# A hybrid attention layer's kernel: one power and one spread of the roots, x times root ahead of the adaLN copy, and the last root on ScalarE

## The chip, the cores and the metric

The kernel runs on 8 cores of one Trainium2 chip, one program with different data on each. The metric is the device time of one execution in microseconds, which is that of the slowest core. The kernel before took 171.55 us, the median of 3 runs from 171.21 to 171.92.

## What is computed

One decoder layer over 512 tokens of width 1024, in float32. Only its beginning and its end matter here; two groups of attention heads lie between them.

```python
shift, scale, gate = jnp.split(jax.nn.silu(c) @ w_ada + b_ada, 3, axis=-1)
h = rms_norm(x, g_pre) * (1.0 + scale[:, None, :]) + shift[:, None, :]
proj = h @ w_in
...
y = jnp.concatenate([y_fox, y_nsa], axis=-1) @ w_out
return x + gate[:, None, :] * rms_norm(y, g_post)
```

`rms_norm` divides each token by the root of its mean square plus 1e-6. `shift` and `scale` come from a vector c of 1024 numbers times a matrix w_ada (adaLN).

## The kernel before, in words

Each core owns 64 of the 512 tokens for everything that is per query, but computes the keys and values of all 512 tokens itself. The model width is cut into eight pieces of 128, indexed c or k. x comes transposed: `xT[:, c, :]` has 128 model columns on the partitions and the 512 tokens along the free axis. SyncE issues nearly all loads in one long list, `UNITS`, into eleven slots of `raw`. The list begins with two halves of the adaLN weights and one piece of input weights ("w6") for each c.

All matmuls that need float32 accuracy are done as three: a value is split into a rounded part (`w_hi`, `h_hi`, by ScalarE as a rule) and the rest (`w_lo` by GpSimd, line 343; `h_lo` by VectorE, line 607).

No scheduler orders the work; the order on each engine is that of its block of code, and semaphores tie the blocks together. The beginning, which the change touches, runs like this:

- **Mean squares.** ScalarE and VectorE square the pieces of x as they land, TensorE adds them over the model width with a matrix of ones, and VectorE takes the diagonal of four 32-column pieces (line 578, four times) into `var[:, m]`, m = 0 to 3. Each has one token per partition, 128 tokens per column.
- **Roots.** GpSimd raises `var` to the power -0.5 (line 336), in two instructions of two columns each. TensorE spreads each column over all partitions (`spread_roots`, line 904), one matmul a column, into `RSTD_BANK`. The first two are spread between the two halves of the first adaLN product, the last two behind the second half.
- **adaLN.** `ada_half` (line 913) multiplies silu(c) by half of the 1024 rows of w_ada, for 128 columns of shift and of scale. It needs its half of the weights landed. When both halves are done (`ada_ready`), VectorE copies the sums out of PSUM (`ada_copy`, line 573), TensorE transposes them (`columns`, line 932), and VectorE adds the pieces and forms `shift` and `amul` (`modulation`, lines 590 to 594).
- **h.** For c = 0 VectorE multiplies `xT` by the roots straight out of PSUM (line 612). Then h = xT * amul + shift is made twice: as `h_hi`, for c = 0 tokens 0 to 255 by ScalarE (line 396) and 256 to 511 by VectorE (line 602), and as `h32` by VectorE (line 604), from which `h_lo` comes (line 607). For c > 0 ScalarE makes the whole `h_hi`.
- **First projection.** TensorE waits for both parts of `h_hi` and for `w_hi`, then runs six matmuls (line 992). While it works on piece c, the adaLN product, copy and columns of piece c + 1 are put between its matmuls (lines 913, 932 among 996 and 1001). VectorE goes in the order modulation(c), cut_h(c), normalise(c + 1) (line 585: xT times the root for the next piece), ada_copy(c + 1). GpSimd makes `w_lo(0)` as soon as `h_hi` is complete.

At the end, ScalarE squares the two halves of the output with a running sum (line 542), TensorE adds the sums over the pairs of partitions (lines 1374, 1376), VectorE divides by 1024 and adds epsilon (line 877), GpSimd takes the power -0.5 (line 368), and VectorE multiplies and adds the residual (line 881). SyncE then stores the 128 x 512 result.

Of the kernel before, what the change touches and what calls it, by code (L numbers as in the profile page):

```python
# [24 lines left out]
P = 128  # L25
SEQ = 512
# [73 lines left out]
def core_program(nc, d):  # L100

    with ExitStack() as ctx:
# [57 lines left out]
        rinv = sb("rinv", [P, NI])  # L160
        ssq = sb("ssq", [P, 3])
        rstd_o = sb("rstd_o", [P, 1])
        mhalf = sb("mhalf", [P, NT + 1])
        rows = sb("rows", [P, 2, 512])
        xres = sb("xres", [P, 512])
# [35 lines left out]
        with ExitStack() as ffs:  # L201
# [42 lines left out]
        y_done, yT_ready, yT_done, o_ready = (sem(n) for n in ("y_done", "yT_ready", "yT_done", "o_ready"))  # L244
        osq_done, osum_ready, ovar_done, orstd_done, omul_done, o_done, stored = (sem(n) for n in (
            "osq_done", "osum_ready", "ovar_done", "orstd_done", "omul_done", "o_done", "stored"))
        dve_own = sem("dve_own")
# [78 lines left out]
        def _(pool):  # L326
# [4 lines left out]
            pool.memset(hid[:, :, :], 0.0).then_inc(fills_done, 1)  # L331
            pool.memset(hsum[:, :], 0.0).then_inc(fills_done, 1)
            pool.wait_ge(fills_done, 2)
            for m in (0, 2):
                pool.wait_ge(var_done, m + 2)
                pool.tensor_tensor(rstd_col[:, m:m + 2], var[:, m:m + 2], mhalf[:, m:m + 2], ALU.pow).then_inc(root_done, 1)

# [12 lines left out]

            pool.wait_ge(h_hi_done, 2)
            for n in range(7):
# [12 lines left out]
            for n in range(KD + 4, len(SPLIT)):  # L365
                low(n)
            pool.wait_ge(ovar_done, 1)
            pool.tensor_tensor(rstd_o[:, :], ssq[:, 2:3], mhalf[:, 0:1], ALU.pow).then_inc(orstd_done, 1)  # L368


        @block.scalar
        def _(act):
# [17 lines left out]
            for c in range(KD):  # L390
                high(c)
                act.wait_ge(xn_done, c + 1)
                act.wait_ge(mod_done, 2 * c + 2)

                n = SEQ // 2 if c == 0 else SEQ
                act.activation(h_hi[:, c, 0:n], xT[:, c, 0:n], ACT.Identity, bias=shift[:, c:c + 1], scale=amul[:, c:c + 1])\  # L396
                   .then_inc(h_hi_done, 1)
                if c == 0:
                    act.activation(rstd[:, :], RSTD_BANK[:, :], ACT.Copy).then_inc(rstd_done, 1)
                if c == 5:  # L400
                    act.wait_ge(xo_in, 16)
                    act.activation(sq_odd[:, 0, :].rearrange("p (k t) -> p k t", k=KD), x_own[:, :, :], ACT.Square)\
                       .then_inc(osq_own, 1)
# [44 lines left out]

            act.wait_ge(fills_done, 6)
            act.wait_ge(q_used, KD)  # L450
# [53 lines left out]
            for s in range(NI + 1):  # L504
# [30 lines left out]
                if s == N_NSA + 2:  # L535
                    yT_copy(0)
                    yT_copy(1)
            for n in range(2, NPAIR):
                yT_copy(n)
            for half in range(2):  # L540
                act.wait_ge(o_ready, half + 1)
                act.activation(o_sb[:, 256 * half:256 * half + 256], OUT_BANK[half][:, 0:256], ACT.Square,
                               accum_out=ssq[:, half:half + 1]).then_inc(osq_done, 1)


        @block.vector
        def _(dve):
# [49 lines left out]
            def cut_h(c):  # L597
                dve.wait_ge(mod_done, 2 * c + 2)
                dve.wait_ge(xn_done, c + 1)
                if c == 0:  # L600
                    n = SEQ // 2
                    dve.tensor_scalar(h_hi[:, 0, n:SEQ], xT[:, 0, n:SEQ], amul[:, 0:1], shift[:, 0:1], ALU.mult, ALU.add)\
                       .then_inc(h_hi_done, 1)
                dve.tensor_scalar(h32[:, :], xT[:, c, :], amul[:, c:c + 1], shift[:, c:c + 1], ALU.mult, ALU.add).then_inc(h32_done, 1)
                dve.wait_ge(h32_done, c + 1)
                dve.wait_ge(h_hi_done, c + 2)
                dve.tensor_tensor(h_lo[:, c, :], h32[:, :], h_hi[:, c, :].bitcast(F32), ALU.subtract).then_inc(h_cut, 1)


            ada_copy(0)  # L610
            dve.wait_ge(rstd_ready, 1)
            dve.tensor_tensor(xT[:, 0, :], xT[:, 0, :], RSTD_BANK[:, :], ALU.mult).then_inc(xn_done, 1)
            for c in range(KD):
                modulation(c)
# [257 lines left out]
            for half in range(2):  # L872
                c = slice(256 * half, 256 * half + 256)
                dve.wait_ge(osq_done, half + 1)
                dve.tensor_tensor(o_sb[:, c], OUT_BANK[half][:, 0:256], gg[:, c], ALU.mult).then_inc(omul_done, 1)
            dve.wait_ge(osum_ready, 1)
            dve.tensor_scalar(ssq[:, 2:3], bank[5][:, 0:1], 1.0 / DM, EPS, ALU.mult, ALU.add).then_inc(ovar_done, 1)  # L877
            dve.wait_ge(orstd_done, 1)
# [7 lines left out]
        def _(pe):  # L886
# [67 lines left out]
            def own_spread():  # L954

                pe.wait_ge(root_done, 3)
                pe.wait_ge(mod_done, 16)
# [19 lines left out]
            pe.wait_ge(root_done, 1)  # L977
            spread_roots(range(2))
            ada_half(0, 1).then_inc(ada_ready, 1)
            pe.wait_ge(root_done, 2)  # L980
            spread_roots(range(2, NT)).then_inc(rstd_ready, 1)
            columns(0)
# [3 lines left out]
            for c in range(2):  # L986
                pe.wait_ge(hi_done, c + 1)
                pe.wait_ge(h_hi_done, c + 2)
                for i in range(6):
# [494 lines left out]
```

## Time and profile before

The profiled execution took 171.75 us in all; 0.20 us above the median of the runs. All times below are of its trace unless they say "median". A start is counted from the core's first instruction.

| what | us |
|---|---|
| median of 3 runs | 171.55 (171.21 to 171.92) |
| profiled execution, whole | 171.75 |
| its span on the slowest core, core 2 | 169.8 |
| spans of the other cores | 167.9 to 169.7 |
| TensorE busy in the span | 160.6 (95%) |
| VectorE busy | 90.9 (54%) |
| ScalarE busy | 65.1 (38%) |
| GpSimd busy | 49.9 (29%) |
| mean granted TensorE clock, core 2 | 0.999 |

How to read rows. A row of the timeline gives start, length, engine, line, operation, `out<-in` with shapes, and in brackets how long the engine had been idle before it and what ended that. PE is TensorE's matmul, PEld its weight load, DVE VectorE, ACT ScalarE, POOL GpSimd. A float32 matmul appears as two, so that "x4" of line 904 is two matmuls of the code.

### The profile page before, as it was taken

Reading aid. Unit: us, or ns where it says so; the run is one execution under the profiler, and the core shown is the slowest. Engines: PE = TensorE matmul, PEld = TensorE weight load, DVE = VectorE, ACT = ScalarE, POOL = GpSimd, SP = SyncE. Lnnn points to the kernel's source line nnn. Section 1 sums busy time; section 2 is a strip of 40 time slices with the busy share of each in tenths; the row PEclk is TensorE's granted clock in tenths of the full one; section 3 lists DMA queues with packets and bytes.
Section 4 is the critical chain, followed back from the end, with each engine's and each line's share of the span. In section 5 each row is a group of like instructions: output and inputs, shape, how many; then the busy total and the mean of one; then the engine's idle time right before and its main releaser. Section 6 shows DMA issues by size and latency. Waiting matters only on the chain.

```text
span 169.8 us, 3188 instructions; the slowest of 8 cores (167.9 to 169.8 us)
## 1 busy us (share of the span) xinstructions
PE 160.6 (95%) x1239; PEld 116.1 (68%) x1239; DVE 90.9 (54%) x189; ACT 65.1 (38%) x129; POOL 49.9 (29%) x44
## 2 busy tenths in 40 slices
PE   6986899999999999999999999999999999999990
PEld 6963566666866785378899887777787866556650
DVE  0232685775366459976940044995884376106322
ACT  3140413333223138725140252469836243135120
POOL 3003160444340503899943050333343000000001
PEclk9999999999999999999999999999999999999999
DMA  5899999999999999899968295044952979995001
GB/s 85 219 274 310 340 306 309 327 326 317 285 309 324 319 313 301 215 267 305 367 186 253 59 300 151 0 125 127 308 168 90 269 248 340 302 340 231 4 0 64
DMA packets 15135, 39.83 MB, mean 235 GB/s; under 512 B 3088, under 2 KB 3600, under 8 KB 15120
## 3 DMA queue, kind: packets, MB, share of 16 engines
q1 hardware_dynamic: 14832, 39.51, 75.2%
q8 instruction: 10, 0.16, 0.5%
q10 hardware_dynamic: 288, 0.11, 0.4%
q14 instruction: 5, 0.04, 0.1%
HBM read 39.35 MB, written 0.26 MB: 233 GB/s over the span
## 4 chain that ended last, share of the span: by engine, by line
PE 63%; issue 22%; DMA 7%; SPq 2%; ACT 1%; DVE 1%; POOL 1%; POOLq 0%; ACTq 0%
PE bank L889 14%; PE bank L891 12%; PE bank L890 12%; DMA raw<-in_ada 7%; PE bank L913 5%; PE bank L1032 4%; PE bank L1081 2%; PE bank L996 2%; SPq L293 2%; PE bank L992 2%; PE bank L1216 2%; PE bank L1001 2%; PE bank L1190 2%; PE bank L1235 1%; PE bank L932 1%
## 5 line engine op out<-in xcount | busy, mean ns | idle before, releaser
L343 POOL TENSOR_TENSOR w_lo<-raw,w_hi 128x768 fp32r<-128x768 f32 (+2 forms) x24 | 37.5, 1570 | 51.3 <-ACT w_hi L388 46.6
L388 ACT ACTIVATE w_hi<-raw 128x768 fp32r<-128x768 f32 (+2 forms) x24 | 16.8, 701 | 18.0 <-DMA raw<-in_w 13.2
L889 PE MATMUL bank<-w_hi,h_hi 128*128 128x264 f32 (+1 forms) x64 | 23.0, 359 | 0.0
L889 PE MATMUL bank<-h_hi,w_hi 128*128 128x512 f32 x52 | 21.7, 416 | 0.0
L890 PE MATMUL bank<-w_lo,h_hi 128*128 128x264 f32 (+1 forms) x64 | 21.6, 337 | 0.0
L891 PE MATMUL bank<-w_hi,h_lo 128*128 128x264 f32 (+1 forms) x64 | 21.5, 337 | 0.0
L891 PE MATMUL bank<-h_hi,w_lo 128*128 128x512 f32 x52 | 20.4, 393 | 0.0
L890 PE MATMUL bank<-h_lo,w_hi 128*128 128x512 f32 x52 | 20.4, 392 | 0.0
L1032 PE MATMUL bank<-raw,h_own 128*64 128x512 f32 x64 | 16.0, 607 | 0.0
L498 ACT ACTIVATE pT<-bank 128x512 f32<-128x512 f32 x12 | 7.1, 595 | 18.1 <-PE bank L1216 18.1
L889 PEld LDWEIGHTS bank<-w_hi,h_hi 128*128 128x128 f32 x64 | 12.0, 188 | 2.6 <-POOL w_lo L343 0.8
L396 ACT ACTIVATE h_hi<-xT,shift,amul 128x512 fp32r<-128x512 f32 (+1 forms) x8 | 6.3, 790 | 18.3 <-DVE amul L594 18.3
L891 PEld LDWEIGHTS bank<-w_hi,h_lo 128*128 128x128 f32 x64 | 12.0, 188 | 1.3
L890 PEld LDWEIGHTS bank<-w_lo,h_hi 128*128 128x128 f32 x64 | 12.1, 189 | 1.0
L939 PE MATMUL bank<-q_bd 128*128 128x128 f32 x70 | 11.2, 321 | 1.6 <-POOL q_bd L329 1.6
L889 PEld LDWEIGHTS bank<-h_hi,w_hi 128*128 128x128 f32 x52 | 9.8, 188 | 3.5 <-issue 2.1
L939 PEld LDWEIGHTS bank<-q_bd 128*128 128x128 f32 x70 | 10.2, 230 | 2.3 <-POOL q_bd L329 1.6
L368 POOL TENSOR_TENSOR rstd_o<-ssq,mhalf 128x1 f32<-128x1 f32 x1 | 0.6, 552 | 36.6 <-DVE ssq L877 36.6
L891 PEld LDWEIGHTS bank<-h_hi,w_lo 128*128 128x128 f32 x52 | 9.8, 188 | 2.2
L890 PEld LDWEIGHTS bank<-h_lo,w_hi 128*128 128x128 f32 x52 | 9.8, 188 | 1.4
L778 DVE SCALAR_TENSOR_TENSOR gacc<-raw,silc,gacc 128x1024 f32<-128x1024 f32 x7 | 10.1, 1442 | 0.1
L913 PE MATMUL bank<-raw,silc 128*32 128x256 f32 x128 | 8.9, 386 | 1.2 <-DMA raw<-in_ada 1.1
(205 smaller groups left out, 258.6 us busy)
## 6 DMA issues: line engine op xcount, KB each, us to landing
raw<-in_ada SPq DMA_DIRECT2D x16, 512.0 KB, 14.1
raw<-in_wq SPq DMA_DIRECT2D x8, 512.0 KB, 12.9
raw<-in_gate SPq DMA_DIRECT2D x8, 512.0 KB, 3.9
raw<-in_wz SPq DMA_DIRECT2D x8, 512.0 KB, 7.8
raw<-in_wo SPq DMA_DIRECT2D x8, 512.0 KB, 10.3
raw<-in_w SPq DMA_DIRECT2D x8, 384.0 KB, 13.3
raw<-in_w2nd SPq DMA_DIRECT2D x8, 260.0 KB, 9.1
raw<-in_fv SPq DMA_DIRECT2D x8, 256.0 KB, 4.5
```

What stands on the lines that cost most here:

```text
L293: sp.dma_start(xT[:, k0:k1, :], d["xT"][:, k0:k1, 0:SEQ]).then_inc(x_in[i], 16)
L343: pool.tensor_tensor(w_lo[:, s, 0:w], raw[:, UNIT[u] % NRAW, 0:w], w_hi[:, s, 0:w].bitcast(F32), ALU.subtract).then_inc(split_done, 1)
L388: act.activation(w_hi[:, n % NSPLIT, 0:w], raw[:, UNIT[u] % NRAW, 0:w], ACT.Copy).then_inc(hi_done, 1)
L396: act.activation(h_hi[:, c, 0:n], xT[:, c, 0:n], ACT.Identity, bias=shift[:, c:c + 1], scale=amul[:, c:c + 1])\
L498: act.activation(pT[:, s % 2, :], PT_BANK[:, :], ACT.Copy).then_inc(pt_copied, 1)
L778: dve.scalar_tensor_tensor(gacc[:, :], src, silc[:, 0, k:k + 1], gacc[:, :], ALU.mult, ALU.add)\
L889: pe.matmul(dst, l_hi, r_hi, start=start, stop=False)
L890: pe.matmul(dst, l_hi, r_lo, start=False, stop=False)
L891: return pe.matmul(dst, l_lo, r_hi, start=False, stop=stop)
L913: last = pe.matmul(ADA_BANK[32 * j:32 * j + 32, 0:2 * P], silc[:, 0, k:k + 1].to_broadcast([P, 32]), w[:, 256 * j:256 * j + 256], start=(h ...
L939: pe.matmul(AWAKE_BANK[:, 0:P], q_bd[:, 0, :], q_bd[:, 0, :], start=True, stop=True)
L1032: last = pe.matmul(dst[HD * h:HD * h + HD, :], h_own[:, k, :], w[:, 512 * h:512 * h + 512], start=(k == 0), stop=(k == KD - 1))
```

## The change

It does four things.

1. GpSimd raises all four columns of `var` to the power in one instruction, once all four are there. TensorE spreads all four in one go, behind adaLN half a and ahead of half b.
2. VectorE multiplies xT by the roots first, then copies the adaLN sums. Before it was the other way round.
3. VectorE makes the whole `h_hi` of piece 0, 512 tokens wide. ScalarE makes none of it.
4. The last root: ScalarE takes a square root with scale 1/1024 and bias epsilon out of PSUM, VectorE its reciprocal. The instructions of VectorE (line 877) and GpSimd (line 368) go. A square root of a constant, whose result nobody reads, is put behind ScalarE's last copy of `pT`.

```diff
@@ gpsimd
+            pool.memset(eps[:, :], EPS).then_inc(fills_done, 1)
             pool.wait_ge(fills_done, 2)
-            for m in (0, 2):
-                pool.wait_ge(var_done, m + 2)
-                pool.tensor_tensor(rstd_col[:, m:m + 2], var[:, m:m + 2], mhalf[:, m:m + 2], ALU.pow).then_inc(root_done, 1)
+            pool.wait_ge(var_done, NT)
+            pool.tensor_tensor(rstd_col[:, 0:NT], var[:, 0:NT], mhalf[:, 0:NT], ALU.pow).then_inc(root_done, 1)
...
-            pool.wait_ge(h_hi_done, 2)
+            pool.wait_ge(h_hi_done, 1)
...
-            pool.wait_ge(ovar_done, 1)
-            pool.tensor_tensor(rstd_o[:, :], ssq[:, 2:3], mhalf[:, 0:1], ALU.pow).then_inc(orstd_done, 1)
@@ scalar
-                n = SEQ // 2 if c == 0 else SEQ
-                act.activation(h_hi[:, c, 0:n], xT[:, c, 0:n], ACT.Identity, bias=shift[:, c:c + 1], scale=amul[:, c:c + 1])\
-                   .then_inc(h_hi_done, 1)
+                if c:
+                    act.activation(h_hi[:, c, :], xT[:, c, :], ACT.Identity, bias=shift[:, c:c + 1], scale=amul[:, c:c + 1])\
+                       .then_inc(h_hi_done, 1)
...
+            act.activation(root_o[:, 1:2], eps[:, :], ACT.Sqrt)
             for n in range(2, NPAIR):
                 yT_copy(n)
...
+            act.wait_ge(osum_ready, 1)
+            act.activation(root_o[:, 0:1], bank[5][:, 0:1], ACT.Sqrt, bias=eps[:, 0:1], scale=1.0 / DM).then_inc(oroot_done, 1)
@@ vector
                 if c == 0:
-                    n = SEQ // 2
-                    dve.tensor_scalar(h_hi[:, 0, n:SEQ], xT[:, 0, n:SEQ], amul[:, 0:1], shift[:, 0:1], ALU.mult, ALU.add)\
-                       .then_inc(h_hi_done, 1)
+                    dve.tensor_scalar(h_hi[:, 0, :], xT[:, 0, :], amul[:, 0:1], shift[:, 0:1], ALU.mult, ALU.add).then_inc(h_hi_done, 1)
...
-            ada_copy(0)
             dve.wait_ge(rstd_ready, 1)
             dve.tensor_tensor(xT[:, 0, :], xT[:, 0, :], RSTD_BANK[:, :], ALU.mult).then_inc(xn_done, 1)
+            ada_copy(0)
...
-            dve.wait_ge(osum_ready, 1)
-            dve.tensor_scalar(ssq[:, 2:3], bank[5][:, 0:1], 1.0 / DM, EPS, ALU.mult, ALU.add).then_inc(ovar_done, 1)
+            dve.wait_ge(oroot_done, 1)
+            dve.reciprocal(rstd_o[:, :], root_o[:, 0:1]).then_inc(orstd_done, 1)
@@ tensor
             ada_half(0, 0)
             pe.wait_ge(root_done, 1)
-            spread_roots(range(2))
+            spread_roots(range(NT)).then_inc(rstd_ready, 1)
             ada_half(0, 1).then_inc(ada_ready, 1)
-            pe.wait_ge(root_done, 2)
-            spread_roots(range(2, NT)).then_inc(rstd_ready, 1)
             columns(0)
```

The other waits on `h_hi_done`, `root_done` and `fills_done` are counted to match.

TensorE before, from the last filler matmuls (line 939) ahead of adaLN half a to the first projection (line 992):

```order
L939 MATMUL bank<-q_bd 128x128
L913 MATMUL bank<-raw,silc 32x256 [waits raw_landed0]
L913 MATMUL bank<-raw,silc 32x256 x3
L904 MATMUL bank<-kon,rstd_col 128x128 [waits root_done]
L904 MATMUL bank<-kon,rstd_col 128x128
L913 MATMUL bank<-raw,silc 32x256 [waits raw_landed1]
L913 MATMUL bank<-raw,silc 32x256 x3
L904 MATMUL bank<-kon,rstd_col 128x128 [waits root_done]
L904 MATMUL bank<-kon,rstd_col 128x128
L932 MATMUL bank<-kon,ada_sb 128x128 [waits ada_copied]
L932 MATMUL bank<-kon,ada_sb 128x128
```

The same stretch now:

```order
L940 MATMUL bank<-q_bd 128x128
L914 MATMUL bank<-raw,silc 32x256 [waits raw_landed0]
L914 MATMUL bank<-raw,silc 32x256 x3
L905 MATMUL bank<-kon,rstd_col 128x128 [waits root_done]
L905 MATMUL bank<-kon,rstd_col 128x128 x3
L914 MATMUL bank<-raw,silc 32x256 [waits raw_landed1]
L914 MATMUL bank<-raw,silc 32x256 x3
L933 MATMUL bank<-kon,ada_sb 128x128 [waits ada_copied]
L933 MATMUL bank<-kon,ada_sb 128x128
```

The two spreads of the last columns moved ahead of half b (`raw_landed1`), so half b now stands behind the whole power.

ScalarE's last instructions now, from the copy of `pT` to the end of the program (before, the table load and both `root_o` rows are missing there, and nothing else):

```order
L498 ACTIVATE pT<-bank 128x512 [waits pv_done,pt_ready]
L538 ACT_TABLE_LOAD
L538 ACTIVATE root_o<-eps 128x1
L502 ACTIVATE yT<-bank 128x128 [waits yT_ready] x2
L543 ACTIVATE o_sb,ssq<-bank 128x256 [waits o_ready] x2
L546 ACTIVATE root_o<-bank,eps 128x1 [waits osum_ready]
```

The table of the square root is loaded ahead of the copies of `yT`, and no further load stands between it and the last root.

## Rows read from the trace of the kernel before

**Rows 1.** The cores view: span and mean granted clock of the slowest core.
```profile
core 2: 169.8 us, clock 0.999
```

**Rows 2.** Timeline, first projection on core 2; on core 1, and that core's last root.
```profile
20.86 1.62 PE L992 MATMUL bank<-h_hi,w_hi 128*128 128x512 f32 x6 [0.77 <-ACT h_hi L396]
...
19.26 1.63 PE L992 MATMUL bank<-h_hi,w_hi 128*128 128x512 f32 x6 [0.77 <-ACT h_hi L396]
...
164.20 0.55 POOL L368 TENSOR_TENSOR rstd_o<-ssq,mhalf 128x1 f32<-128x1 f32 x1 [36.58 <-DVE ssq L877]
```

**Rows 3.** Timeline of core 0, from the mean squares to the first projection.
```profile
15.77 0.08 DVE L578 DVE_READ_ACCUMULATOR2_ANT var<- 128x1 f32 x1
15.78 1.37 POOL L336 TENSOR_TENSOR rstd_col<-var,mhalf 128x2 f32<-128x2 f32 x2 [13.86 <-DVE var L578]
...
16.55 0.52 PEld L904 LDWEIGHTS bank<-kon,rstd_col 128*128 128x128 f32 x4 [0.57 <-POOL rstd_col L336]
...
17.19 0.16 PEld L913 LDWEIGHTS bank<-raw,silc 128*32 128x32 f32 x8
...
18.44 0.44 PE L932 MATMUL bank<-kon,ada_sb 128*128 128x128 f32 x2
18.51 0.69 DVE L612 TENSOR_TENSOR xT<-xT,bank 128x512 f32<-128x512 f32 x1
...
19.11 0.16 DVE L590 TENSOR_REDUCE ada_col<-bank 128x2 f32<-128x8 f32 x1
...
19.74 0.41 DVE L602 TENSOR_SCALAR h_hi<-xT,amul,shift 128x256 fp32r<-128x256 f32 x1
20.07 0.54 DVE L604 TENSOR_SCALAR h<-xT,amul,shift 128x512 f32<-128x512 f32 x1
...
20.88 1.61 PE L992 MATMUL bank<-h_hi,w_hi 128*128 128x512 f32 x6 [1.11 <-ACT h_hi L396]
```

**Rows 4.** Timeline of core 0, during the first projection, to the columns of piece 1.
```profile
20.82 1.84 POOL L343 TENSOR_TENSOR w_lo<-raw,w_hi 128x768 fp32r<-128x768 f32 x1 [3.67 <-ACT h_hi L396]
20.84 2.36 DVE L607 TENSOR_TENSOR h_lo<-h,h_hi 128x512 fp32r<-128x512 f32 x1 [0.23 <-ACT h_hi L396]
...
23.12 0.68 DVE L585 TENSOR_TENSOR xT<-xT,rstd 128x512 f32<-128x512 f32 x1
23.73 0.41 DVE L573 COPY ada_sb<-bank 128x256 f32<-128x256 f32 x1
23.79 1.84 POOL L343 TENSOR_TENSOR w_lo<-raw,w_hi 128x768 fp32r<-128x768 f32 x1 [1.13 <-ACT w_hi L388]
24.23 0.37 PEld L932 LDWEIGHTS bank<-kon,ada_sb 128*128 128x128 f32 x2
```

**Rows 5.** Timeline of core 2, adaLN half b.
```profile
17.50 0.16 PEld L913 LDWEIGHTS bank<-raw,silc 128*32 128x32 f32 x8 [0.27 <-DMA raw<-in_ada]
```

**Rows 6.** Timeline of core 0, a later meeting of VectorE and GpSimd, and a free call.
```profile
86.36 0.48 DVE L706 CAST selm_r<-selm_raw 128x640 fp32r<-128x640 f32 x1
86.42 1.59 POOL L343 TENSOR_TENSOR w_lo<-raw,w_hi 128x520 fp32r<-128x520 f32 x1 [1.77 <-ACT w_hi L388]
...
89.12 1.31 POOL L343 TENSOR_TENSOR w_lo<-raw,w_hi 128x520 fp32r<-128x520 f32 x1 [1.11 <-ACT w_hi L388]
```

**Rows 7.** Groups of ScalarE by line and shape: busy us, mean ns; its table load.
```profile
L523 ACT ACT_TABLE_LOAD x1 | 1.3, 1283 | 0.0
```

**Rows 8.** Timeline of core 2, the end.
```profile
158.90 0.28 ACT L502 ACTIVATE yT<-bank 128x128 f32<-128x128 f32 x1 [2.27 <-PE bank L1300]
...
165.18 0.30 PEld L1376 LDWEIGHTS bank<-ssq,kon 128*128 128x128 f32 x2 [0.35 <-ACT o_sb L542]
...
165.60 0.16 DVE L877 TENSOR_SCALAR ssq<-bank 128x1 f32<-128x1 f32 x1
165.84 0.55 POOL L368 TENSOR_TENSOR rstd_o<-ssq,mhalf 128x1 f32<-128x1 f32 x1 [36.58 <-DVE ssq L877]
166.43 0.75 DVE L881 SCALAR_TENSOR_TENSOR o_sb<-o_sb,rstd_o,xres 128x512 f32<-128x512 f32 x1 [0.67 <-POOL rstd_o L368]
```

More of the change, by code:

```diff
@@ L160, in core_program @@
         rinv = sb("rinv", [P, NI])
-        ssq = sb("ssq", [P, 3])
+        ssq = sb("ssq", [P, 2])
         rstd_o = sb("rstd_o", [P, 1])
         mhalf = sb("mhalf", [P, NT + 1])
+        eps = sb("eps", [P, 1])
+        root_o = sb("root_o", [P, 2])
         rows = sb("rows", [P, 2, 512])
@@ L244, in core_program @@
         y_done, yT_ready, yT_done, o_ready = (sem(n) for n in ("y_done", "yT_ready", "yT_done", "o_ready"))
-        osq_done, osum_ready, ovar_done, orstd_done, omul_done, o_done, stored = (sem(n) for n in (
-            "osq_done", "osum_ready", "ovar_done", "orstd_done", "omul_done", "o_done", "stored"))
+        osq_done, osum_ready, oroot_done, orstd_done, omul_done, o_done, stored = (sem(n) for n in (
+            "osq_done", "osum_ready", "oroot_done", "orstd_done", "omul_done", "o_done", "stored"))
         dve_own = sem("dve_own")
@@ L447, in hid_act @@
                                ACT.Tanh, scale=0.5).then_inc(hid_tanh, 1)
-            act.wait_ge(fills_done, 6)
+            act.wait_ge(fills_done, 7)
             act.wait_ge(q_used, KD)
@@ L600, in cut_h @@
                 if c == 0:
-                    n = SEQ // 2
-                    dve.tensor_scalar(h_hi[:, 0, n:SEQ], xT[:, 0, n:SEQ], amul[:, 0:1], shift[:, 0:1], ALU.mult, ALU.add)\
-                       .then_inc(h_hi_done, 1)
+                    dve.tensor_scalar(h_hi[:, 0, :], xT[:, 0, :], amul[:, 0:1], shift[:, 0:1], ALU.mult, ALU.add).then_inc(h_hi_done, 1)
                 dve.tensor_scalar(h32[:, :], xT[:, c, :], amul[:, c:c + 1], shift[:, c:c + 1], ALU.mult, ALU.add).then_inc(h32_done, 1)
                 dve.wait_ge(h32_done, c + 1)
-                dve.wait_ge(h_hi_done, c + 2)
+                dve.wait_ge(h_hi_done, c + 1)
                 dve.tensor_tensor(h_lo[:, c, :], h32[:, :], h_hi[:, c, :].bitcast(F32), ALU.subtract).then_inc(h_cut, 1)
-            ada_copy(0)
             dve.wait_ge(rstd_ready, 1)
             dve.tensor_tensor(xT[:, 0, :], xT[:, 0, :], RSTD_BANK[:, :], ALU.mult).then_inc(xn_done, 1)
+            ada_copy(0)
             for c in range(KD):
@@ L954, in own_spread @@
             def own_spread():
-                pe.wait_ge(root_done, 3)
+                pe.wait_ge(root_done, 2)
                 pe.wait_ge(mod_done, 16)
@@ L987, in _ @@
                 pe.wait_ge(hi_done, c + 1)
-                pe.wait_ge(h_hi_done, c + 2)
+                pe.wait_ge(h_hi_done, c + 1)
                 for i in range(6):
```

## The prediction, made before the changed kernel was run

> **What bounds the kernel now.** I read the cores view first: the slowest core spans 169.8 us at a granted clock of 0.999 [rows 1], so both levels of TensorE's clock need no thought here, it stays at the upper one, 2.4 GHz. Then the timeline around the first projection and the last root, on two cores that start it 1.6 us apart. Core 2 starts it at 20.86 [rows 2] and its last root at 165.84 [rows 8]; core 1 at 19.26 and 164.20 [rows 2]. From first projection to last root that is 144.98 and 144.94 us. A core that begins 1.6 us late is still 1.6 us late at the end: between these two places no load and no other engine gives anything back. Let T be the start of the first projection. The time is then T of the slowest core, plus a fixed middle, plus the chain of the last root, and the change touches what sets T, the first few microseconds behind T, and that chain.
>
> Two things set T. On core 0 (which starts at 20.88, as late as core 2) it is the chain of the roots: mean squares to 15.85, power, spread, xT times root, coefficients, h_hi [rows 3]. On core 2 it is a load: half b of adaLN waits 0.27 us for its weights, until 17.50 [rows 5]. Which kind of core is the slowest depends on how the loads fall, so I work out both.
>
> **Part 1, roots and adaLN, core 0.** The power now waits for the fourth mean square, done at 15.85 [rows 3]. A result of VectorE reaches GpSimd 0.08 later (165.76 to 165.84 [rows 8]), so it starts at 15.93 instead of 15.78. Its length has no row. Two calls of two columns took 1.37, so 0.69 each [rows 3]; one column took 0.55 [rows 8]. A column more costs 0.14, four cost 0.69 + 2 x 0.14 = 0.97; the bounds are 0.69 (columns are free) and 1.37 (as two calls). I take 0.97, since the two rows differ only in the columns. It ends at 16.90, where the second call ended at 17.15 before: all the roots come 0.25 earlier. The price is elsewhere. TensorE loads the first root 0.08 after the power (16.47 to 16.55), two matmuls hold it 0.64 until half b at 17.19, and two more cost 0.52 [rows 3]. Now: 16.90 + 0.08 + 0.64 + 0.52 = 18.14 for half b, 0.95 later than 17.19. Before, half b ran while GpSimd did the second power; now it stands behind all of it.
>
> From half b to the columns it is 1.25 (17.19 to 18.44), the columns take 0.44, and 0.03 later VectorE may start `ada_col`: 18.14 + 1.25 + 0.47 = 19.86. Before it started at 19.11 and not at 18.91, being queued behind xT times root [rows 3]; the swap of part 2 takes that 0.20 away. In the new order xT times root falls under TensorE's half b and costs nothing, if the roots are spread at 18.14 and the sums are copied near 18.9; so 0.75 is lost net at `ada_col`.
>
> The Trainium skill (GPSIMD Engine Reference, Performance versus the Vector engine) puts GpSimd's two-input elementwise work near 2.6 cycles an element behind a fixed part. By that, two more columns are free and the sum for core 0 is 0.28 lower; the 0.14 per column of the power in the rows speaks against it, and I go by the rows.
>
> **Part 2, h_hi whole on VectorE.** From `ada_col` to h_hi it is 0.63 (19.11 to 19.74). 512 elements of the same operation took 0.54, with float32 output [rows 3]; the rounded output of 256 elements, 0.41, is no sign of a slower rate. TensorE followed a VectorE copy within 0.09 (24.14 to 24.23 [rows 4]). T = 19.86 + 0.63 + 0.54 + 0.09 = 21.12, against 20.88: **+0.24**. So 0.51 of the 0.75 comes back, mostly since ScalarE's half was late on this core.
>
> Core 2: TensorE was free at 17.23, two more matmuls make 17.75 for half b, 0.25 past the landing. T = 17.75 + 1.25 + 0.47 + 0.63 + 0.54 + 0.09 = 20.73, against 20.86: **-0.13**. The roots (part 1) hide in the wait for the load here.
>
> **Part 3, behind T.** GpSimd starts `w_lo` when h_hi is complete, and VectorE's operations then stand: `h_lo` took 2.36 on core 0 and ended 0.54 after GpSimd did (23.20 and 22.66), where a two-input operation of that size takes 0.69 [rows 3, 4]. Before, `h32` was nearly over when GpSimd began. Now h_hi on VectorE is twice as wide, and `h32` starts 0.08 before its end, at 20.95, until 21.49. GpSimd starts at 21.11. Whoever has begun goes on: a call that began 0.06 behind a VectorE cast took 1.59 instead of 1.31, so it needed what they share from 0.14 after its start and got it when the cast ended [rows 6]. So `w_lo` loses 21.49 - 21.25 = 0.24 and ends at 23.19, `h_lo` at 23.73, and the copy of the sums of piece 1, 0.53 behind it as before, runs from 24.26 to 24.67. The columns of piece 1 can start at 24.76; TensorE would be there at 24.23 + 0.24 = 24.47. It had almost no spare time before (copy done 24.14, columns 24.23 [rows 4]), so it now stalls: **+0.29**, on core 2 as well. Behind it the order is unchanged, so this is paid once. Bounds: 0.05 if `w_lo` isn't held up; 0.52 if GpSimd goes first and `h32` ends 0.28 after it (as the larger part of `h_lo` did), with a full 0.69 for `h_lo`.
>
> **Part 4, the last root.** TensorE's sum reached VectorE at 165.60; power and hops made the last operation start at 166.43 [rows 8]. ScalarE's root of one column has no row; a copy of 128 columns out of PSUM took 0.28 [rows 8]. I take that: 165.88, a hop of 0.04 (166.39 to 166.43), the reciprocal at 0.16 as any one-column VectorE operation, another 0.04: 166.12, so **-0.31**. Bounds: -0.43 with 0.16 for the root, -0.04 with 0.55. The table load for the square root, 1.28 [rows 7], and the dummy, 0.28, lie in ScalarE's idle 2.27 ahead of its next copy of yT at 158.90 [rows 8]; without that cover they would cost up to 1.56. The new memset lies in GpSimd's idle time ahead of the power.
>
> **Sum.** Core 0: +0.24 + 0.29 - 0.31 = +0.22. Core 2: -0.13 + 0.29 - 0.31 = -0.15. Both stood level, so core 0 decides: 171.75 + 0.22 = 171.97 for the profiled execution. That one lay 0.20 over the median, so I forecast 171.75. About 0.9 us, 0.5%, is what a measurement of this kernel can tell from no change; so: no difference.
>
> **Rivals.**
> - **xT of piece 1 meets the next w_lo: slower.** On core 0 the multiplication of xT for piece 1 started at 23.12, and GpSimd's next `w_lo` at 23.79 [rows 4]. That GpSimd start hangs on a load and doesn't move. xT does: it starts 0.08 before `h_lo` ends, at 23.65. Both need the shared part about 0.14 after their start, so VectorE wins by 0.14 only. If `h_lo` ends more than that later (if part 3 costs 0.43 or more, or the load comes earlier), xT stands until 25.63, ends at 26.17, the copy at 26.51, the columns at 26.60: a stall of 2.13 instead of 0.29, 171.75 + 1.84 = 173.6. For it: cores that are late by their roots meet an early load. Against: the slowest core may be one like core 2, and a shorter power restores the margin. The Trainium skill (SBUF — State Buffer, Who interferes with whom) has the rule: a VectorE operation with two SBUF inputs, or one using both ports, and a GpSimd operation that reads SBUF exclude each other for a whole instruction, and who issues first goes first. The 2.36 of `h_lo` agrees.
> - **Columns and meeting are cheap: faster, though little.** Power 0.69, part 3 0.05: core 0 at 0.24 - 0.28 + 0.05 - 0.31 = -0.30, core 2 at -0.39; 171.45, and 171.25 if the root too takes 0.16 or the loads are kinder. For it: the first power let TensorE go within 0.77 of its start; against: one column against two.
> - **All bounds high.** Power 1.37 and GpSimd first: 0.24 + 0.40 + 0.52 - 0.31 = +0.85, 172.4.
> - **The edit doesn't do what it says**, a table load between square and root on the end's path, would cost 1.28; the order of ScalarE shows none there, so it has no chance of its own.
>
> **How the numbers follow.** Forecast 0.60, meeting of xT and w_lo 0.20, cheap 0.12, high 0.08. The forecast's own bounds for core 0 are 0.24 - 0.28 + 0.05 - 0.43 = -0.42 and 0.24 + 0.40 + 0.52 - 0.04 = +1.12, so 171.1 to 172.7; that holds most of 0.80. Taking in the meeting gives 171.1 to 173.6. Faster by over 0.5%: 0.02 of the forecast and 0.04 of cheap, 0.06. Slower: the meeting's 0.20, 0.02 of the forecast, 0.04 of high, 0.26. The rest, 0.68, is the same.
>
> **What would show it.** Right: one power near 0.97; half b directly behind four spreads and, on cores that don't wait for weights, about 0.95 later against the mean squares; h_hi 0.54 long; the first `w_lo` some 0.24 longer than 1.84; columns of piece 1 waiting for VectorE's copy; the last operation 0.52 instead of 0.83 behind TensorE's sum; first projection to TensorE's last sum longer by 0.29. Wrong: a `w_lo` of 1.84 with an `h_lo` that ends soon after it, a power of 0.7, or a middle that shrinks, which would mean that something there had waited after all. A line 585 of over 2 us on the slowest core would be the first rival.

## The result, and the profile after

The changed kernel took 172.36 us, the median of 20 runs (170.87 to 175.29), against 171.58 (171.09 to 172.67, 20 runs) for the kernel before, run beside it. The ratio is 1.0035, 95% interval 1.0018 to 1.0051: 0.6 us slower, within the 0.5% that I called no difference, but not nothing. This ratio, like all below, leaves out executions more than 1.5% above the fastest of the same kernel, three of the changed kernel's 20 and the profiled one among them, so it is not the quotient of the two medians (1.0045). The forecast was 171.75.

The profiled execution took 173.81 us, 1.45 above that median, so its slowest core is not typical, and I read it core by core. First the cores view of the changed kernel:

```profile
core 4: 170.3 us, clock 0.994
core 5: 172.0 us, clock 0.990
```

Core 5 is 1.7 us behind the next. Its mean squares ended late, and something in the middle cost it more than most; both are found below by cutting each core's time at four starts: the last read of a mean square (call it S), the first projection (T), the weight load of TensorE's last sum, and the last VectorE operation. From T to the last sum is what I call the middle. In microseconds:

| | before | after |
|---|---|---|
| S to T, core 0 | 5.11 | 5.45 |
| S to T, core 1 and core 5 | 4.77, 4.78 | 5.46, 5.46 |
| S to T, core 2 | 5.98 | 5.46 |
| S to T, all cores | 4.77 to 5.98 | 5.45 to 5.47 |
| T to the last sum, cores 1, 4, 5 | 144.28, 144.77, 144.29 | 145.97, 146.01, 145.99 |
| T to the last sum, the other five | 144.22 to 144.32 | 144.31 to 144.48 |
| last sum to last operation | 1.24 to 1.25 | 0.91 to 0.92 |

**The front.** Timeline of core 0 of the changed kernel, against [rows 3]:

```profile
15.19 0.08 DVE L581 DVE_READ_ACCUMULATOR2_ANT var<- 128x1 f32 x1
15.42 1.03 POOL L338 TENSOR_TENSOR rstd_col<-var,mhalf 128x4 f32<-128x4 f32 x1 [13.46 <-DVE var L581]
...
16.50 1.16 PE L905 MATMUL bank<-kon,rstd_col 128*128 128x128 f32 x8 [0.41 <-POOL rstd_col L338]
17.59 0.16 PEld L914 LDWEIGHTS bank<-raw,silc 128*32 128x32 f32 x8
...
17.77 0.69 DVE L612 TENSOR_TENSOR xT<-xT,bank 128x512 f32<-128x512 f32 x1 [2.50 <-PE bank L905]
18.37 0.42 DVE L576 COPY ada_sb<-bank 128x256 f32<-128x256 f32 x1
...
19.32 0.17 DVE L593 TENSOR_REDUCE ada_col<-bank 128x2 f32<-128x8 f32 x1 [0.53 <-PE bank L933]
...
19.95 0.55 DVE L604 TENSOR_SCALAR h_hi<-xT,amul,shift 128x512 fp32r<-128x512 f32 x1
```

Read it as one chain: the power ends at 16.45, four spreads run from 16.50, half b follows with no idle time in its row at 17.59, and `ada_col` is now released by the columns (idle 0.53 "<-PE bank L933"), no longer queued behind xT times root. From S to half b it is 2.40, where it was 1.42 in [rows 3]. All eight cores show this chain and the same 5.46: in this execution none waits for half b's weights, as core 2 did before [rows 5].

**Behind T.** Two cores of the same execution. First core 6, from the first `w_lo` to the columns of piece 1, against [rows 4]:

```profile
20.47 2.07 POOL L345 TENSOR_TENSOR w_lo<-raw,w_hi 128x768 fp32r<-128x768 f32 x1 [4.13 <-DVE h_hi L604]
...
20.54 1.63 PE L991 MATMUL bank<-h_hi,w_hi 128*128 128x512 f32 x6 [0.47 <-DVE h_hi L604]
20.88 2.21 DVE L608 TENSOR_TENSOR h_lo<-h,h_hi 128x512 fp32r<-128x512 f32 x1
...
23.02 0.68 DVE L588 TENSOR_TENSOR xT<-xT,rstd 128x512 f32<-128x512 f32 x1
...
23.59 1.84 POOL L345 TENSOR_TENSOR w_lo<-raw,w_hi 128x768 fp32r<-128x768 f32 x1 [1.05 <-ACT w_hi L388]
...
24.09 0.20 PEld L933 LDWEIGHTS bank<-kon,ada_sb 128*128 128x128 f32 x2 [0.23 <-DVE ada_sb L576]
24.13 0.40 PE L933 MATMUL bank<-kon,ada_sb 128*128 128x128 f32 x2
```

The first `w_lo` is 0.23 longer than 1.84 and `h_lo` ends at T + 2.55 instead of T + 2.32. But look at the last two rows: the weight load waited 0.23 for VectorE's copy, while the matmul has no idle time, at T + 3.59, and the kernel before had that matmul at 24.46 on core 0, T + 3.58. The delay costs nothing. Now core 4:

```profile
20.11 1.62 PE L991 MATMUL bank<-h_hi,w_hi 128*128 128x512 f32 x6 [0.47 <-DVE h_hi L604]
20.45 2.21 DVE L608 TENSOR_TENSOR h_lo<-h,h_hi 128x512 fp32r<-128x512 f32 x1
...
22.34 2.02 POOL L345 TENSOR_TENSOR w_lo<-raw,w_hi 128x768 fp32r<-128x768 f32 x1 [0.21 <-ACT w_hi L388]
22.59 2.32 DVE L588 TENSOR_TENSOR xT<-xT,rstd 128x512 f32<-128x512 f32 x1
...
25.30 0.44 PE L933 MATMUL bank<-kon,ada_sb 128*128 128x128 f32 x2 [1.44 <-DVE ada_sb L576]
```

Here GpSimd's second `w_lo` began at 22.34, before `h_lo` had ended (22.66). When `h_lo` ended, GpSimd went first; xT of piece 1 stood until `w_lo` was through at 24.36 and took 2.32 instead of 0.68. The columns came at T + 5.19, 1.60 later than on core 6. This is my first rival, the meeting of xT and the next `w_lo`. It happened on cores 1, 4 and 5, and on no other core is this operation longer than 0.68. Core 5, the slowest, is: S at 16.42 + 5.46 + 145.99 + 0.92 = 168.79, the start of its last operation:

```profile
159.35 1.28 ACT L538 ACT_TABLE_LOAD   x1
160.64 0.20 ACT L538 ACTIVATE root_o<-eps 128x1 f32<-128x1 f32 x1
161.59 0.28 ACT L502 ACTIVATE yT<-bank 128x128 f32<-128x128 f32 x1 [0.75 <-PE bank L1299]
...
167.87 0.30 PEld L1375 LDWEIGHTS bank<-ssq,kon 128*128 128x128 f32 x2 [0.35 <-ACT o_sb L543]
...
168.29 0.26 ACT L546 ACTIVATE root_o<-bank,eps 128x1 f32<-128x1 f32 x1 [0.47 <-PE bank L1375]
168.59 0.16 DVE L878 RECIPROCAL rstd_o<-root_o 128x1 f32<-128x1 f32 x1 [0.31 <-ACT root_o L546]
168.79 0.75 DVE L882 SCALAR_TENSOR_TENSOR o_sb<-o_sb,rstd_o,xres 128x512 f32<-128x512 f32 x1
```

**The end.** From the sum's arrival to the last operation it is 0.50, where [rows 8] had 0.83. The table load and the dummy (the square root whose result nobody reads) are over 0.75 before the next copy of yT, which waits for TensorE as before.

### The profile page after: what moved, and what is told of

Its sections match the earlier page's. It is cut to its first block, busy times and chain, and to the rows that moved or that the text cites. A ratio compares the mean times of both kernels' runs of the same rounds, so it can differ in the third digit from the quotient of the medians.

```text
span 172.0 us, 3189 instructions; the slowest of 8 cores (167.8 to 172.0 us)
## 1 busy us (share of the span) xinstructions
PE 161.4 (94%) x1239; PEld 116.9 (68%) x1239; DVE 91.4 (53%) x189; ACT 65.7 (38%) x131; POOL 51.3 (30%) x43
## 4 chain that ended last, share of the span: by engine, by line
PE 86%; DMA 5%; DVE 5%; ACT 1%; issue 1%; POOL 1%; SPq 0%; DVEq 0%; POOLq 0%
PE bank L890 16%; PE bank L891 14%; PE bank L892 14%; PE bank L1031 9%; DMA xT<-in_xT 5%; PE bank L1315 4%; PE bank L1215 4%; PE bank L914 3%; PE bank L1234 3%; PE bank L1080 2%; PE bank L1189 2%; PE bank L940 2%; PE bank L1000 2%; PE bank L945 1%; DVE xT L588 1%; DVE h_lo L608 1%
## 5 line engine op out<-in xcount | busy, mean ns | idle before, releaser
L345 POOL TENSOR_TENSOR w_lo<-raw,w_hi 128x768 fp32r<-128x768 f32 (+2 forms) x24 | 39.7, 1663 | 49.9 <-ACT w_hi L388 45.7
L396 ACT ACTIVATE h_hi<-xT,shift,amul 128x512 fp32r<-128x512 f32 x7 | 5.7, 816 | 26.7 <-DVE amul L597 26.7
L940 PE MATMUL bank<-q_bd 128*128 128x128 f32 x70 | 11.9, 332 | 1.6 <-POOL q_bd L331 1.6
L940 PEld LDWEIGHTS bank<-q_bd 128*128 128x128 f32 x70 | 10.8, 240 | 2.5 <-POOL q_bd L331 1.6
L608 DVE TENSOR_TENSOR h_lo<-h,h_hi 128x512 fp32r<-128x512 f32 x8 | 7.1, 882 | 3.0 <-ACT h_hi L396 3.0
```

Source lines behind the costliest of these rows:

```text
L345: pool.tensor_tensor(w_lo[:, s, 0:w], raw[:, UNIT[u] % NRAW, 0:w], w_hi[:, s, 0:w].bitcast(F32), ALU.subtract).then_inc(split_done, 1)
L940: pe.matmul(AWAKE_BANK[:, 0:P], q_bd[:, 0, :], q_bd[:, 0, :], start=True, stop=True)
```

## The experiments

My theory after the result: the front costs 0.69 on a core that waits for nothing, the last root gives 0.33 back, the stall of 0.29 that I forecast behind T is nothing, and the meeting, 1.6 us on each core that it strikes, makes up the rest. The rival: the meeting is only a matter of that one execution's late core, and the loss lies in the front and in `h_lo` alone.

The first run of each of the next four kernels was on a chip whose cores 0 to 3 had a lower granted clock (0.96 to 0.99) in every execution; there I compare cores 4 to 7 alone, by the span of the slowest of them. Before: 168.80, standard error 0.12.

### The last root alone

```diff
@@ the kernel before, with part 4 of the change and nothing else
+            act.activation(root_o[:, 1:2], eps[:, :], ACT.Sqrt)
...
+            act.activation(root_o[:, 0:1], bank[5][:, 0:1], ACT.Sqrt, bias=eps[:, 0:1], scale=1.0 / DM).then_inc(oroot_done, 1)
```

> The kernel before with the last root on ScalarE alone. Both theories of the slowdown (the meeting of xT for piece 1 with the second w_lo; the front chain, half b behind all the roots) leave this part a gain: the last VectorE operation starts 0.90 to 0.91 us behind the load of TensorE's last sum instead of 1.25, so 0.34 us less, a ratio near 0.998. No operation of line 585 over 0.7 us on any core. If the root were the cause (a table load in a bad place), the ratio would be over 1.000.

> The last root on ScalarE alone, once more: 0.33 us less on every core, ratio 0.998.

Timeline of core 7 in the first of the two runs, the end:

```profile
163.44 0.30 PEld L1380 LDWEIGHTS bank<-ssq,kon 128*128 128x128 f32 x2 [0.35 <-ACT o_sb L544]
...
163.86 0.26 ACT L547 ACTIVATE root_o<-bank,eps 128x1 f32<-128x1 f32 x1 [0.47 <-PE bank L1380]
...
164.35 0.75 DVE L885 SCALAR_TENSOR_TENSOR o_sb<-o_sb,rstd_o,xres 128x512 f32<-128x512 f32 x1
```

0.91 from first to last row. All cores show 0.91 or 0.92, T to the last sum is 144.33 to 144.37 on cores 4 to 7 (144.22 to 144.32 before on all cores but core 4), and no xT is longer than 0.7. Cores 4 to 7: 168.60 (0.06) against 168.80. On a second chip the ratio was 0.9979 (0.9955 to 1.0002), 171.33 against 171.65: 0.36 us faster, as the 0.33 says, with an interval that just holds no change.

### The change with the meeting excluded

```diff
@@ the changed kernel, gpsimd, ahead of the second w_lo
+                if n == 1:
+                    pool.wait_ge(xn_done, 2)
```

> The changed kernel, but GpSimd starts its second w_lo only when xT for piece 1 is normalised. Meeting theory: no xT multiplication over 0.7 us on any core; first projection to the load of TensorE's last sum is 144.3 to 144.5 us on all eight cores, none at 146.0; the ratio to before falls from 1.0035 to about 1.000, and the slow executions above 172.5 go. Front chain theory: the ratio stays at 1.002 to 1.004, since the front is untouched. If the held w_lo is late for TensorE, the middle grows on all cores.

> The changed kernel with the second w_lo held, once more. Working it out from the pieces: first projection 0.69 later on cores that don't wait for weights, middle 0.06 longer, end 0.33 shorter: +0.4 us there, -0.1 to 0 on cores that wait for half b; ratio 1.001 to 1.002, if the meeting was about half of the change's loss. If the meeting was all of it: 1.000 or less. If it was nothing: 1.0035.

GpSimd's second `w_lo` now waits until xT of piece 1 is multiplied; I call this wait the guard. Timeline of core 4 in the first run:

```profile
20.20 1.62 PE L993 MATMUL bank<-h_hi,w_hi 128*128 128x512 f32 x6 [0.47 <-DVE h_hi L606]
...
23.44 1.85 POOL L345 TENSOR_TENSOR w_lo<-raw,w_hi 128x768 fp32r<-128x768 f32 x1 [1.23 <-DVE xT L590]
```

On cores 4 to 7 S to T was 5.46, no xT was longer than 0.68, and T to the last sum was 144.35 to 144.37 with `h_lo` ending at T + 2.56. So the late `h_lo` alone costs nothing. The slowest of those cores took 169.13 (0.16), 0.33 more than before: the front less the last root is 0.69 - 0.33 = 0.36. On the second chip the ratio was 1.0018 (0.9994 to 1.0041). Beside the change's 1.0035 that gives the meeting about half of the loss, though the intervals overlap. One expectation failed: the executions above 172.5 did not go, there were 3 of 12. But in all three the slowest core had a low granted clock (0.968, 0.983, 0.985), and such cores occur in the kernel before as well (3 of its 17 executions on the third chip, at 0.981 to 0.986).

The spans of all executions say more than the ratio. I counted those whose slowest core spanned 170.4 us or more at a granted clock of 0.99 or more: 12 of the changed kernel's 20, 1 of 12 with the guard, and none of the 54 of the kernel before on the second and third chip. The guarded kernel has the same late T, so what it lacks is the meeting. No trace of those executions was kept, so that each of the 12 had the meeting is inferred. The profiled execution, with the meeting seen on its slowest core, is one of the 12 and not in the ratio, so the ratio makes the meeting's share look smaller.

One core of the second run shows that the guard was not complete. Timeline of core 6 there:

```profile
20.55 0.69 DVE L610 TENSOR_TENSOR h_lo<-h,h_hi 128x512 fp32r<-128x512 f32 x1
20.61 2.33 POOL L345 TENSOR_TENSOR w_lo<-raw,w_hi 128x768 fp32r<-128x768 f32 x1 [4.67 <-ACT w_hi L390]
21.16 2.33 DVE L590 TENSOR_TENSOR xT<-xT,rstd 128x512 f32<-128x512 f32 x1
```

`w_hi` was late, so `h_lo` ran free and GpSimd asked while it ran; xT then stood behind the first `w_lo` instead. It was over at 23.49, and T to the last sum was 144.55: it cost 0.2, not 1.6. (Core 0 of this execution has 145.01 without any meeting: TensorE waited 0.56 us there, at 82.82, for `q_lo`, a wait that comes back in the section on the roots alone.)

### The change with the roots as before

```diff
@@ the changed kernel, gpsimd, vector and tensor
+            for m in (0, 2):
+                pool.wait_ge(var_done, m + 2)
+                pool.tensor_tensor(rstd_col[:, m:m + 2], var[:, m:m + 2], mhalf[:, m:m + 2], ALU.pow).then_inc(root_done, 1)
...
+            spread_roots(range(2))
             ada_half(0, 1).then_inc(ada_ready, 1)
+            pe.wait_ge(root_done, 2)
+            spread_roots(range(2, NT)).then_inc(rstd_ready, 1)
```

with `ada_copy(0)` back ahead of xT times root. What stays of the change is the whole `h_hi` on VectorE and the last root on ScalarE.

> The change without its first two parts: two powers, the spreads on both sides of half b, adaLN copy first as before; h_hi whole on VectorE and the last root on ScalarE as in the change. Front chain theory: the first projection starts 4.6 us behind the start of the last mean square's read on cores that don't wait for weights (before 4.77 on core 1; changed 5.46), and the ratio is 0.996 to 0.998. Meeting theory: the same ratio, since with the first projection that much earlier against the loads the second w_lo no longer comes before h_lo is done; so no xT multiplication over 0.7 us. If h_hi on VectorE were what hurts, the ratio would stay over 1.000.

> Roots split and adaLN copy first as before, h_hi whole on VectorE, last root on ScalarE, no hold on the second w_lo; once more. First projection 4.66 us behind the last mean square's read where no load is waited for, last operation 0.91 behind the load of the last sum: 0.4 us less than before, ratio 0.997 to 0.998. If the whole h_hi brings nothing over the last root alone: 0.998. If the meeting still happens: single executions over 172.5.

Timeline of core 1 in the second run, the last mean square, half b and the first projection:

```profile
14.53 0.08 DVE L582 DVE_READ_ACCUMULATOR2_ANT var<- 128x1 f32 x1
...
15.95 0.64 PE L915 MATMUL bank<-raw,silc 128*32 128x256 f32 x8
...
19.19 1.61 PE L994 MATMUL bank<-h_hi,w_hi 128*128 128x512 f32 x6 [0.65 <-DVE h_hi L605]
```

S to T is 4.66, so the whole `h_hi` gives 0.11 by itself (4.77 before), and the roots of the change cost 5.46 - 4.66 = 0.80. Half b starts 1.42 behind S here, 2.40 in the changed kernel. No core had the meeting. One core's middle was long all the same, 145.82 on core 4 of the first run: TensorE waited 1.25 us, until 35.77, for adaLN weights of a later piece. Loads can stretch the middle too, in any of these kernels. Cores 4 to 7 on the first chip: 168.50 (0.15). Beside the kernel before on a third chip: 170.67 against 171.28, ratio **0.9967 (0.9949 to 0.9985)**. Parts 3 and 4 of the change without parts 1 and 2 beat the kernel before by more than the measurement's uncertainty, by 0.6 us; 0.11 + 0.33 = 0.44 of that has a row. This kernel and the changed one never ran side by side.

### The roots alone

```diff
@@ the kernel before, with parts 1 and 2 of the change
+            pool.wait_ge(var_done, NT)
+            pool.tensor_tensor(rstd_col[:, 0:NT], var[:, 0:NT], mhalf[:, 0:NT], ALU.pow).then_inc(root_done, 1)
...
+            spread_roots(range(NT)).then_inc(rstd_ready, 1)
             ada_half(0, 1).then_inc(ada_ready, 1)
```

> Only the first two parts of the change: one power, one spread ahead of half b, xT times root ahead of the copy; h_hi split and the last root as before. Front chain theory: first projection 5.6 us behind the start of the last mean square's read on cores that don't wait for weights, 0.5 to 0.8 later than before, so a ratio of 1.003 to 1.006. Meeting theory: h_lo ends 2.32 behind the first projection here and not 2.56, so the meeting is rarer than in the change, but with the first projection later it still happens on a core now and then; where it does, the middle is 1.6 longer. If the front costs nothing on the slowest core (it waits for a load), the ratio is 1.000.

> Only one power, one spread ahead of half b and xT times root ahead of the copy; once more. First projection 5.57 us behind the last mean square's read on every core (before 4.77 to 5.98), end unchanged at 1.25; meeting on some cores, where the middle is 1.37 longer. Ratio 1.004 to 1.006; if the front chain alone counts, 1.003.

S to T was 5.57 or 5.58 on all cores of both runs, the end 1.25. The meeting came on cores 0, 1 and 6 in the first, on 2 and 6 in the second, though `h_lo` ended at T + 2.32 as before: a later T against the same loads is enough. Timeline of core 2, the slowest of the second run (first projection at 20.86):

```profile
22.88 2.00 POOL L342 TENSOR_TENSOR w_lo<-raw,w_hi 128x768 fp32r<-128x768 f32 x1 [0.24 <-ACT w_hi L387]
23.11 2.31 DVE L584 TENSOR_TENSOR xT<-xT,rstd 128x512 f32<-128x512 f32 x1
...
25.81 0.44 PE L931 MATMUL bank<-kon,ada_sb 128*128 128x128 f32 x2 [1.19 <-DVE ada_sb L572]
```

T to the last sum was 145.64, against 144.2 on cores without it, core 1 apart. Cores 4 to 7 of the first chip: 169.51 (0.19). The ratio in the second run, 1.0124 (1.0081 to 1.0168, 6 runs), is well above the expectation of at most 1.006. Two of the six executions have a slowest core with a granted clock of 0.984 and took 173.78 and 174.38; the other four took 172.50 to 173.22, about 0.9% over the kernel before. A core with the meeting that waits for no load is 0.80 + 1.37 = 2.17 us late here, 1.3%; so the meeting must have fallen on the slowest core more often than I had allowed.

Core 1 of the second run has a middle of 145.36 without the meeting:

```profile
79.92 0.64 ACT L387 ACTIVATE w_hi<-raw 128x520 fp32r<-128x520 f32 x1 [6.14 <-DMA raw<-in_w2nd]
...
83.40 1.97 PE L1078 MATMUL bank<-raw,B 128*62 128x128 f32 x32 [1.00 <-DVE q_lo L677]
```

ScalarE waited for a load and cast it first; `q_hi`, behind it, came at 81.51, VectorE's `q_lo` from that at 82.12, and TensorE had stood 1.00 us for `q_lo`. That is a late load and no meeting, and this core was not the slowest.

### The split roots with the guard

```diff
@@ the kernel of the section on the roots as before, gpsimd
+                if n == 1:
+                    pool.wait_ge(xn_done, 2)
```

> As the run with the roots split as before, h_hi whole on VectorE and the last root on ScalarE, and GpSimd's second w_lo held until xT for piece 1 is normalised. Both theories: first projection 4.66 us behind the last mean square's read on cores that don't wait for weights (before 4.77), last operation 0.91 behind the load of TensorE's last sum (before 1.25), middle 144.35 on every undisturbed core: 0.4 us under the kernel before, ratio 0.996 to 0.998.

171.52 against 171.65, ratio 1.0003 (0.9982 to 1.0024): not the gain expected. S to T was 4.65 or 4.66 where no load was waited for and 0.91 or 0.92 at the end, and the mean span of the eight cores fell by 0.3 (168.66 to 168.35). But the time outside the slowest span was 2.11 in this kernel and 1.92 before, which no row explains. So this run neither confirms nor refutes the gain of the same kernel without the guard, and I count that one, on another chip, as shown once.

### One power, spread behind half b

```diff
@@ the changed kernel with the guard; tensor
             pe.wait_ge(root_done, 1)
+            ada_half(0, 1).then_inc(ada_ready, 1)
             spread_roots(range(NT)).then_inc(rstd_ready, 1)
-            ada_half(0, 1).then_inc(ada_ready, 1)
```

and the adaLN copy first again; in the code half b stands ahead of the wait for the power.

> One power of four columns, and all four spreads behind half b; adaLN copy first; h_hi whole on VectorE, the last root on ScalarE, second w_lo held. Half b runs under the power again. Front chain theory: on cores that don't wait for weights, xT times root starts 2.6 us behind the last mean square's read and the first projection 4.45 behind it (changed kernel 5.46, split roots 4.66); on cores that wait for half b the projection comes 3.7 behind its landing instead of 3.2. So the ratio is 0.995 to 0.999, depending on which cores are slowest. If the power's length and not the place of half b were what costs, the projection would stay over 5 us behind.

Timeline of core 0, from the last mean square to the first projection:

```profile
15.01 0.08 DVE L583 DVE_READ_ACCUMULATOR2_ANT var<- 128x1 f32 x1
...
15.24 1.03 POOL L338 TENSOR_TENSOR rstd_col<-var,mhalf 128x4 f32<-128x4 f32 x1 [13.28 <-DVE var L583]
...
16.05 0.16 PEld L916 LDWEIGHTS bank<-raw,silc 128*32 128x32 f32 x8 [0.83 <-DMA raw<-in_ada]
...
16.61 0.97 PEld L907 LDWEIGHTS bank<-kon,rstd_col 128*128 128x128 f32 x8 [0.41 <-POOL rstd_col L338]
...
19.73 1.63 PE L993 MATMUL bank<-h_hi,w_hi 128*128 128x512 f32 x6 [0.85 <-DVE h_hi L606]
```

S to T is 4.72 where 4.45 was expected. The power was over at 16.27, but half b had waited until 16.05 for its weights, and the spreads behind it began at 16.61 and not at 16.32 (0.05 behind the power, as in the changed kernel); without that 0.29 it would be 4.43. So one power of four columns is harmless once half b doesn't stand behind it: what costs is the place of half b, not the power. The price is on cores whose weights come later. In this execution all eight cores waited for half b, 0.83 to 1.88 us, and S to T reached 5.77, since the four spreads stand behind that wait; with the split roots two of them are done by then. Ratio 0.9988 (0.9975 to 1.0001); the kernel that differs only in that half b and the copy stand behind the spreads had 1.0018 (0.9994 to 1.0041) on the same chip.

### The meeting forced on every core

```diff
@@ the changed kernel, vector, ahead of xT times root for piece 1
+                    if c == 0:
+                        dve.wait_ge(split_done, 2)
```

> The changed kernel, but VectorE waits for the end of the second w_lo before it normalises xT for piece 1, so that the order of the meeting is forced on every core. Meeting theory: on each core the middle is 1.4 us longer or more (145.7 and up; 146.0 where the second w_lo starts right behind the first, more where its load comes later), and the time is 1.5 to 2.5 us over the changed kernel without a meeting, ratio to before 1.009 to 1.016. If the lost time in the changed kernel came from something else on those cores (a late load, the clock), the middle stays at 144.4 here.

VectorE waits for the second `w_lo` before it multiplies xT. 174.8 against 171.28, ratio 1.0209 (1.0179 to 1.0239, four executions; a fifth took 193.35): more than the 1.009 to 1.016 expected. Windows of core 4, then of core 0 (busy time of PE, PEld, DVE, ACT, POOL; granted clock; DMA share; GB/s):

```profile
24.00:26.00 2.00, 0.40 (x3) 0.07 (x2) 1.03 (x2) 0.00 (x0) 0.81 (x1) 1.00 1.00 313
26.00:28.00 2.00, 2.00 (x10) 1.52 (x10) 1.11 (x4) 0.91 (x2) 0.00 (x0) 1.00 0.99 300
```

```profile
22.00:24.00 2.00, 0.74 (x4) 0.25 (x2) 0.19 (x1) 0.00 (x0) 1.78 (x1) 1.00 1.01 299
24.00:26.00 2.00, 1.11 (x6) 0.98 (x7) 1.40 (x6) 0.00 (x0) 0.00 (x0) 0.98 0.98 346
26.00:28.00 2.00, 2.00 (x7) 1.52 (x6) 1.57 (x3) 1.55 (x2) 0.32 (x1) 0.50 1.01 329
28.00:30.00 2.00, 2.00 (x7) 1.37 (x5) 0.27 (x1) 0.00 (x0) 1.96 (x1) 0.66 0.97 339
```

On core 4 TensorE stood 1.60 us at the columns, the clock stayed at 1.00, and T to the last sum was 146.16: the stall and little else. On core 0 it stood 2.15, until 24.89, and from about 26 the granted clock was 0.50, TensorE's lower level of 1.2 GHz, in one window and 0.66 in the next. T to the last sum was 148.18. Of the 3.83 over 144.35, the columns being late (T + 5.89 instead of T + 3.59) explain 2.30, and 1.5 is left; 0.50 and 0.34 missing from two windows of 2 us is 1.7. Five cores show such middles (148.17 to 148.70). Core 2 does not, though it stood 2.23 us, no less than core 0; its middle was 146.79, its window behind the stall this:

```profile
26.00:28.00 2.00, 1.97 (x10) 1.60 (x10) 1.11 (x4) 0.80 (x2) 0.00 (x0) 1.00 0.99 298
```

The other executions agree that the stall and the low clock go together: in the four behind the ratio, 19 of 32 cores have a mean granted clock of 0.990 or less, in the 17 of the kernel before on this chip 3 of 136. But the stall's length alone doesn't decide it. In the profiled execution the expectation was exceeded by the clock, not by the meeting.

## Why the prediction came out as it did

The parts here are numbered as in the prediction's headings: its Part 2 is the whole `h_hi` (part 3 of the change), its Part 3 the time behind T.

- **No difference, 171.75.** The forecast held, at 1.0035, but its sum had errors of opposite sign: the front was too small, and a stall of 0.29 was in it that did not come. That it ended near the measured time is in part luck and no proof of its steps.
- **Parts 1 and 2, +0.24 on core 0: mis-sized, and worked out for the wrong core.** S to T was to rise from 5.11 to 5.35; it rose to 5.45. The power took 1.03, not 0.97, and VectorE's read reached it 0.15 after its end, not 0.08; the four spreads held half b 1.09, not 1.16; from half b to `ada_col` it was 1.73, not 1.72, and h_hi released TensorE after 0.14, not 0.09. The real error is of choice. Core 0 in [rows 3] was held by ScalarE's half of `h_hi` (20.15, where VectorE's began at 19.74); a core held by nothing, as core 1 or 5 (4.77), lost 0.69. I worked out only cores 0 and 2 and left out those of 4.77, since they were not the slowest in that execution. After the change all cores have the same 5.46, so the slowest is the one whose x comes last, and for it 0.69 counts, unless it was held before.
- **Core 2, -0.13: not tested.** S to T went from 5.98 to 5.46, but the two executions differ in their loads: before, half b's weights came 2.62 behind S [rows 5], and in the changed kernel's no core waited for them. How much of the 0.52 is the change's can't be told from this.
- **The swap of xT times root and the copy.** As forecast, xT times root lies under half b (17.77 to 18.46), and `ada_col` is released by the columns.
- **Part 3, the stall of +0.29: this step failed.** The mechanism upstream of it was right: `w_lo` 2.07 for 2.08, `h_lo` at T + 2.55 for 2.61. But I read the spare time off the weight load of the columns (24.23, [rows 4]), which runs ahead of the matmul. The matmul had 0.23 more, and needed it all. The guarded kernel, with `h_lo` late and a middle of 144.35, as in the kernel with the last root alone, shows that the stall is nothing.
- **Part 4, -0.31:** measured -0.33. The root took 0.26 (0.28 taken), the reciprocal 0.16. The table load and dummy were covered. The middle is 0.06 to 0.08 longer in the kernels with this part, from the first of them on, which takes some of it back and which I can't explain.
- **The meeting, chance 0.20: too low.** The mechanism was right, but I tied it to part 3's size, and asked only whether `h_lo` would end later. It is T against the load that decides: GpSimd started its second `w_lo` at T + 2.89 or later before; with T 0.69 later that comes down to about T + 2.20, where `h_lo` (until T + 2.55) still runs. I had moved T by 0.24. It struck 3 of 8 cores in this execution. Its price was 1.64 in the middle, not 2.13, since the `w_lo` that wins began at T + 2.23 rather than T + 2.9, and so ended earlier. The Trainium skill (SBUF — State Buffer, Who interferes with whom) says that a VectorE operation with two SBUF inputs and a GpSimd operation that reads SBUF exclude each other for a whole instruction and that the first to issue goes first. The trace agrees: on core 4 `w_lo` began at 22.34, xT at 22.59, and xT took 2.32.
- **The cheap rival's time.** Its 171.45 is the profiled 171.75 less 0.30; from the median, as the other rivals are worked out, it would be 171.25.
- **The power's length.** Two columns took 0.69 each time and four 1.03, so 0.17 a column. The Trainium skill (GPSIMD Engine Reference, Performance versus the Vector engine) has near 2.6 cycles an element, measured for an add; the estimate that I drew from it, 0.69 for four columns too, did not hold for this operation.

What stays open: the exact share of the meeting in the loss, since the intervals of 1.0035 and 1.0018 overlap and the count of spans (12 of 20 against 1 of 12) comes without traces; how much of the excess of the roots alone (1.0124) is the meeting; the 0.19 us outside the spans of the split kernel with the guard; and the 0.06 to 0.08 by which the middle is longer with the new end.

## What to carry to other kernels

Ask what an instruction stands behind, not only how long it takes: one power of four columns cost at most 0.06 where half b ran beside it, and 0.80 where half b and all it feeds stood behind it. Read spare time on TensorE's matmul row, not on its weight load. When an edit delays an engine's chain against loads that come at their own time, list every pair of operations that was kept apart only by that distance, on the core with the least of it.

## What the hardware showed that I had not expected

- GpSimd got the shared part as soon as the VectorE operation under which it asked had ended: on core 4 of the changed kernel `w_lo` began at 22.34, xT at 22.59, and xT took 2.32, until 0.55 after `w_lo`. In these traces the one whose row began first went first, and by little: in the second run of the roots alone `w_lo` began 0.06 ahead of xT on core 6 and xT took 2.32; on core 5 it began 0.01 behind, xT took 0.68 and `w_lo` 2.36. A `w_lo` that began at 21.76 on core 1 of the kernel with split roots, T + 2.57 and after `h_lo`, took 2.29, and xT its 0.68: a few tenths turn 0.45 for GpSimd into 1.6 for VectorE.
- A stall of 2.15 us of TensorE was followed by a granted clock of 0.50 and then 0.66 over some 4 us, which cost 1.5 more; four more cores, with stalls of 2.22 to 2.64, went the same way. Stalls of 1.60 and even one of 2.23 on other cores of the same execution, and those of 1.44 in the changed kernel, were not followed by it. What else has to come together is open.
